# Splitting the scan's weight tiles on chip in every block, with no split copy in DRAM

### What is the reference?

```python
def hybrid_layer(x, c, w_ada, b_ada, w_in, ...):
    shift, scale, gate = jnp.split(jax.nn.silu(c) @ w_ada + b_ada, 3, axis=-1)
    h = standardize(x) * (1.0 + scale[:, None, :]) + shift[:, None, :]
    q, k, v, g_attn, z, xbc, dt_raw, g_merge = split_columns(h @ w_in, IN_WIDTHS)
    ...
    y_attn = sliding_window_sink_attention(q, k, v, sinks) * jax.nn.silu(g_attn)
    y_ssd = mamba2_ssd_branch(z, xbc, dt_raw, ...)   # conv, SiLU, chunked scan
    mixed = g_a * (y_attn @ w_br_attn) + g_s * (y_ssd @ w_br_ssd)
    res = DEEPNORM_ALPHA * x + gate[:, None, :] * (mixed @ w_out)
    return standardize(res) * ln_g + ln_b
```

### What was edited?

The stores of the split scan tiles in block 0 are gone, and so are their space in `w_parts` and the waits on them. In blocks 1 to 3 the 20 tiles of each block are loaded as in block 0, 512 KB into `w_raw`, and split by ScalarE and GpSimd. The tiles of k, v, q and gate go as before.

```diff
 def ready_split(l):
-    key = LOADS[l]
-    return key in PRE or key[0] == "x" and key[1] > 0 and key[2:] in KEPT
+    return LOADS[l] in PRE
...
             def load(l):
...
                     sp.wait_ge(*s.at(at))
-                    if stores_of_slot(l - SLOTS):
-                        sp.wait_ge(*w_stored[l % SLOTS].at(stores_of_slot(l - SLOTS)))
                 if ready_split(l):
-                    if LOADS[l] in PRE:
-                        i = PRE.index(LOADS[l])
-                        sp.wait_ge(*pre_stored[i % PRE_SLOTS].at(2 * (i // PRE_SLOTS) + 2))
-                    else:
-                        first = LOAD[("x", 0) + LOADS[l][2:]]
-                        sp.wait_ge(*w_stored[first % SLOTS].at(stores_of_slot(first)))
+                    i = PRE.index(LOADS[l])
+                    sp.wait_ge(*pre_stored[i % PRE_SLOTS].at(2 * (i // PRE_SLOTS) + 2))
...
-            def store(l):
-                if l < 0 or LOADS[l][0] != "x" or LOADS[l][1] > 0:
-                    return
-                sp.wait_ge(*lo_ready.at(SPLIT[l] + 1))
-                for part, of in enumerate((w_hi, w_lo)):
-                    sp.dma_start(w_parts[KEPT[LOADS[l][2:]], part], of[:, l % SLOTS, :].bitcast(F32)
-                                 ).then_inc(*w_stored[l % SLOTS].done())
...
             for l in range(1, NL):
-                store(l - STORE_LAG)
                 load(l)
```

More of the change, by code:

```diff
@@ L158 @@
 SLOTS, AHEAD, UBANKS, CONVS = 5, 3, 4, 3
-KEPT = {key[2:]: n for n, key in enumerate(k for k in LOADS if k[0] == "x" and k[1] == 0)}
 PRE = [("k",), ("v",)] + [(kind, kv, j) for kv in range(KV) for kind in ("q", "gate") for j in range(4)]
@@ L172, in ready_split @@
 def ready_split(l):
-    key = LOADS[l]
-    return key in PRE or key[0] == "x" and key[1] > 0 and key[2:] in KEPT
-def kept(l):
-    return len(KEPT) + PRE.index(LOADS[l]) if LOADS[l] in PRE else KEPT[LOADS[l][2:]]
+    return LOADS[l] in PRE
 SPLITS = [l for l in range(NL) if not ready_split(l)]
@@ L185 @@
 LANDED = [sum(2 if ready_split(i) else 1 for i in range(l % SLOTS, l + 1, SLOTS)) for l in range(NL)]
-STORE_LAG = 3
-def stores_of_slot(l):
-    return sum(2 for i in range(l % SLOTS, l + 1, SLOTS) if LOADS[i][0] == "x" and LOADS[i][1] == 0)
 ADA_ACT = ((0, 1, 2, 4),) * 3 + ((0, 1, 2),)
@@ L365, in program @@
         cs_dram = nc.dram_tensor("cs_dram", [NH, OWN], F32, kind="Internal").ap()
-        w_parts = nc.dram_tensor("w_parts", [len(KEPT) + len(PRE), 2, P, KT * P], F32, kind="Internal").ap()
+        w_parts = nc.dram_tensor("w_parts", [len(PRE), 2, P, KT * P], F32, kind="Internal").ap()
         def par(name, n=None, m=None):
@@ L428, in program @@
         pre_stored = [Signal(f"pre_stored{n}", 16) for n in range(PRE_SLOTS)]
-        w_stored = [Signal(f"w_stored{n}", 16) for n in range(SLOTS)]
         csb_landed = [Signal(f"csb_landed{n}", 16) for n in range(2)]
@@ L512, in load @@
                     sp.wait_ge(*s.at(at))
-                    if stores_of_slot(l - SLOTS):
-                        sp.wait_ge(*w_stored[l % SLOTS].at(stores_of_slot(l - SLOTS)))
                 if ready_split(l):
-                    if LOADS[l] in PRE:
-                        i = PRE.index(LOADS[l])
-                        sp.wait_ge(*pre_stored[i % PRE_SLOTS].at(2 * (i // PRE_SLOTS) + 2))
-                    else:
-                        first = LOAD[("x", 0) + LOADS[l][2:]]
-                        sp.wait_ge(*w_stored[first % SLOTS].at(stores_of_slot(first)))
+                    i = PRE.index(LOADS[l])
+                    sp.wait_ge(*pre_stored[i % PRE_SLOTS].at(2 * (i // PRE_SLOTS) + 2))
                     for part, to in enumerate((w_hi, w_lo)):
-                        sp.dma_start(to[:, l % SLOTS, :].bitcast(F32), w_parts[kept(l), part]
+                        sp.dma_start(to[:, l % SLOTS, :].bitcast(F32), w_parts[i, part]
                                      ).then_inc(*w_landed[l % SLOTS].done())
@@ L539, in pre_store @@
                 for part, of in enumerate((pre_hi, pre_lo)):
-                    sp.dma_start(w_parts[len(KEPT) + i, part], of[:, s, :].bitcast(F32)).then_inc(*pre_stored[s].done())
-            def store(l):
-                if l < 0 or LOADS[l][0] != "x" or LOADS[l][1] > 0:
-                    return
-                sp.wait_ge(*lo_ready.at(SPLIT[l] + 1))
-                for part, of in enumerate((w_hi, w_lo)):
-                    sp.dma_start(w_parts[KEPT[LOADS[l][2:]], part], of[:, l % SLOTS, :].bitcast(F32)
-                                 ).then_inc(*w_stored[l % SLOTS].done())
+                    sp.dma_start(w_parts[i, part], of[:, s, :].bitcast(F32)).then_inc(*pre_stored[s].done())
             sp.dma_start(prm[:, :], params).then_inc(prm_landed, 16)
```

### What did one profiled run look like?

One profiled execution on the slowest core, in us unless ns is written; L12 is line 12 of the kernel. 1 busy time (PEld: TensorE's weight loads), 2 busy tenths in 40 slices (PEclk: granted clock), 3 DMA queues, 4 the chain that ended last, 5 costly groups with the idle time before them and its releaser, 6 DMA issues.

```text
span 939.1 us, 13346 instructions; the slowest of 8 cores (929.1 to 939.1 us)
## 1 busy us (share of the span) xinstructions
PE 874.3 (93%) x4888; PEld 738.8 (79%) x4888; DVE 614.3 (65%) x1164; ACT 390.5 (42%) x711; POOL 376.2 (40%) x211
## 2 busy tenths in 40 slices
PE   0378999999999999999999999999999999899995
PEld 0357877877877877877877898888888799899995
DVE  4876785558766768776666733774775764745744
ACT  2446744443433442433442443433524523535551
POOL 1653775412224412223310573361561551534672
PEclk9678999999999999999999999999999999999998
DMA  9889966599986798886745456365464469486461
GB/s 263 270 259 329 287 216 230 158 281 319 304 262 228 246 296 310 304 287 222 233 148 181 136 177 227 115 188 191 134 206 155 146 204 313 146 265 214 130 224 45
DMA packets 63376, 207.63 MB, mean 221 GB/s; under 512 B 6192, under 2 KB 15696, under 8 KB 61776
## 3 DMA queue, kind: packets, MB, share of 16 engines
q1 hardware_dynamic: 54944, 202.56, 66.4%
q10 hardware_dynamic: 8368, 4.23, 1.7%
HBM read 165.83 MB, written 40.93 MB: 220 GB/s over the span
## 4 chain that ended last, share of the span: by engine, by line
PE 82%; DVE 8%; DMA 5%; ACT 2%; issue 2%; POOL 1%; SPq 1%; DVEq 0%; ACTq 0%
PE ubank L634 21%; PE ubank L636 20%; PE ubank L635 20%; PE bank_o L703 5%; DMA w_raw<-w_tiles 4%; PE bank_x L689 3%; PE ubank L735 2%; PE ubank L733 2%; PE ubank L734 2%; PE bank_y L801 1%; DVE th L1346 1%; DMA xn<-x 1%; PE bank_y L604 1%; DVE conv L1474 1%; PE bank_o L796 1%
## 5 line engine op out<-in xcount | busy, mean ns | idle before, releaser
L634 PE MATMUL ubank<-h_hi,w_hi 128*128 128x512 f32 (+3 forms) x944 | 347.1, 368 | 1.8 <-DVE conv L1509 1.5
L636 PE MATMUL ubank<-h_hi,w_lo 128*128 128x512 f32 (+3 forms) x944 | 336.9, 357 | 0.0
L635 PE MATMUL ubank<-h_lo,w_hi 128*128 128x512 f32 (+3 forms) x944 | 336.1, 356 | 0.0
L1908 POOL TENSOR_TENSOR w_lo<-w_raw,w_hi 128x1024 fp32r<-128x1024 f32 x88 | 210.6, 2404 | 262.3 <-ACT w_hi L960 262.2
L634 PEld LDWEIGHTS ubank<-h_hi,w_hi 128*128 128x128 f32 x944 | 178.7, 189 | 28.6 <-issue 3.1
L635 PEld LDWEIGHTS ubank<-h_lo,w_hi 128*128 128x128 f32 x944 | 178.9, 189 | 25.9 <-issue 2.6
L636 PEld LDWEIGHTS ubank<-h_hi,w_lo 128*128 128x128 f32 x944 | 178.5, 189 | 26.2
L1474 DVE SCALAR_TENSOR_TENSOR conv<-ubank,prm,conv 128x509 f32<-128x509 f32 (+2 forms) x192 | 143.7, 749 | 38.2 <-ACT hist L1115 31.9
L1110 ACT ACTIVATE conv<-ubank,prm 128x512 f32<-128x512 f32 x64 | 49.8, 778 | 206.3 <-PE ubank L636 206.3
L1918 POOL TENSOR_TENSOR pre_lo<-pre_raw,pre_hi 128x1024 fp32r<-128x1024 f32 x18 | 43.3, 2407 | 148.6 <-ACT pre_hi L969 148.6
L960 ACT ACTIVATE w_hi<-w_raw 128x1024 fp32r<-128x1024 f32 x88 | 92.1, 1054 | 25.1 <-DMA w_raw<-w_tiles 16.1
(11 more groups left out here) (239 smaller groups left out, 1317.1 us busy)
## 6 DMA issues: line engine op xcount, KB each, us to landing
w_raw<-w_tiles SPq DMA_DIRECT2D x88, 512.0 KB, 3.9
w_hi<-w_parts SPq DMA_DIRECT2D x78, 512.0 KB, 5.9
w_lo<-w_parts SPq DMA_DIRECT2D x78, 512.0 KB, 7.1
ada_w<-w_ada SPq DMA_DIRECT2D x12, 1024.0 KB, 17.4
w_parts<-w_hi SPq DMA_DIRECT2D x20, 512.0 KB, 4.0
w_parts<-w_lo SPq DMA_DIRECT2D x20, 512.0 KB, 5.5
pre_raw<-w_tiles SPq DMA_DIRECT2D x18, 512.0 KB, 5.3
w_parts<-pre_hi SPq DMA_DIRECT2D x18, 512.0 KB, 8.5
```

The source lines that it names most:

```text
L634: pe.matmul(out_ap, a_hi, m_hi, start=first, stop=False)
L635: pe.matmul(out_ap, a_hi, m_lo, start=False, stop=False)
L636: return pe.matmul(out_ap, a_lo, m_hi, start=False, stop=last)
L1908: pool.tensor_tensor(w_lo[:, l % SLOTS, 0:n], w_raw[:, l % SLOTS, 0:n], w_hi[:, l % SLOTS, 0:n].bitcast(F32), ALU.subtract).then_inc(*lo_r ...
```

### What were the times without the change?

| | before |
|---|---|
| time, median of 3 runs | 940.24 us (939.12 to 940.92) |
| profiled execution: its time; span of its slowest core | 940.87 us; 939.1 us (core 4) |
| spans of cores 0 to 7 | 930.2, 938.0, 938.8, 930.1, 939.1, 932.6, 929.1, 937.7 us |
| mean granted clock of cores 0 to 7 | 0.994, 0.979, 0.976, 0.994, 0.976, 0.996, 0.997, 0.977 |
| PE / DVE / ACT / POOL busy, core 4 | 93% / 65% / 42% / 40% |
| moved by DMA, core 4 | 207.63 MB, mean 221 GB/s |
| loads of `w_raw` | 88 of 512 KB, median 3.9 us to landing |
| loads of `w_hi`, `w_lo` from `w_parts` | 78 each of 512 KB, 5.9 and 7.1 us |
| stores from `w_hi`, `w_lo` | 20 each of 512 KB, 4.0 and 5.5 us |
| `pre_raw` to `pre_lo` on POOL | 18, mean 2407 ns |

### Faster or slower?

Run time went up by 1.8%.

| | before | after |
|---|---|---|
| time, median of 4 runs | 939.68 us (938.5 to 940.92) | 957.43 us (956.3 to 958.3, and one of 974.06) |
| ratio after / before | | 1.0185 (95% interval 1.0162 to 1.0208) |
| profiled span, slowest core | 939.1 us (core 4) | 957.9 us (core 3) |
| busy PE / DVE / ACT / POOL | 93 / 65 / 42 / 40% | 92 / 68 / 47 / 55% |
| moved by DMA | 207.63 MB | 155.19 MB |

The kernel became 1.85% slower, about 18 us, where 5.5 us less had been forecast. Executions in which one die ran at a lower clock than the other, such as that of 974.06 us, are left out of every ratio. All rows of after come from a further profile of the same kernel.

The account below looks back on a forecast made before the run. TensorE was taken as the limit from block 0 to the end of block 3. A gain of 3.0 + about 2.5 = 5.5 us on the slow cores, bounded by the others at 930 us, gave 934.7 us, range 931 to 941.

Parts of the forecast that it names:

- off the path: Blocks 1 to 3: the 60 extra splits cost GpSimd 144 us and ScalarE 63 us, without making TensorE wait.
- The arithmetic of busy time: Per group of five tiles, GpSimd would rise from 11.4 to about 23.4 busy of 38.4 us, ScalarE from 13.4 to 18.6.
- The gain at the start: Start of block 0: without stores a weight load lands earlier, saving 3.0 us of wait and about 2.5 us of clock.
- The strongest other side: Block 3: each of 20 added splits delays TensorE by 0.5 us; 10 us come, 5.5 go: 945 us; slower 0.12.

### Why was the prediction wrong?

**Measured and forecast.** Loading the scan's weight tiles unsplit and splitting them in every block took the kernel from 939.7 to 957.4 us, ratio 1.0185 (1.0162 to 1.0208). Forecast were 934.7 us, in a range of 931 to 941.

**The main cause.** GpSimd's 60 additional subtractions, 2.4 us each, shut VectorE out for as long as they ran, and TensorE waited for VectorE. A VectorE operation with two tensor inputs in SBUF did not proceed while a GpSimd operation was reading SBUF; a 128x3 addition that takes 0.16 us alone took up to 2.34 us, ending within 0.02 us of GpSimd. In block 3 of the kernel before the same addition took 0.16 us while GpSimd had nothing to do. TensorE's waits on VectorE from 200 to 780 us rose from 1.8 to 13.9 us. With only these subtractions cut from 1024 to 32 columns, and ScalarE's copies and the halved loads left as after the change, the kernel took 938.7 us, 0.9966 of the kernel before: the whole loss was gone. With the subtractions in full and only the 128x3 addition rewritten to read one SBUF tensor, the ratio was 1.0093, half of the loss back. With memsets in place of the subtractions, which hold GpSimd for about as long (148 us in all instead of 144) and read nothing, the time was 946.9 us and the additions were down from 473 to 219 ns in the mean; for the 8 us that stayed the traces show one-input operations that the memsets delay as well, and edge products delayed by GpSimd's other reading operations. The Trainium skill says the same in "SBUF — State Buffer", section "Who interferes with whom": "A DVE instruction with two SBUF inputs contends with a GpSimd instruction that reads SBUF, not with one that only writes it". The traces agree: 2.34 us under a subtraction, 0.14 us under a memset.

**The step that failed.** The prediction called the extra splits "off the path", since in block 0, where tiles are split on chip, TensorE did not wait, and since GpSimd would have had time to spare (23.4 of 38.4 us). The arithmetic of busy time was right: GpSimd has 88 us in the 149 us of block 1's stretch. What failed is the comparison. Block 0 has no edge to take over from an earlier block: in the kernel before the edge products begin at 215.3 us and the 128x3 additions at 216.7 us, with block 1. So block 0 showed GpSimd at work where VectorE's short two-input operations were missing, and blocks 1 to 3 showed those operations where GpSimd was mostly idle; the change put the two together. Neither busy shares nor a block that splits but has other work beside it could show that. Single rows of the kernel before could: at 326.64 us such an addition took 1.30 us, beside a GpSimd subtraction of 1.30 us that began at 326.62. The prediction priced GpSimd's time, and never asked what VectorE could not do during it.

**What the loss is made of.** 2.7 us are gained until about 220 us, 8.1 us lost over the next block, 6.1 us until the second group of block 3, 3.7 us in the next two groups, 3.6 us to the end; the last figure lies within what one kernel shows from core to core there (208.5 to 215.5 us). Not all is idle time: of the 8.1 us TensorE is idle for 4.3, and its granted clock is 0.98 over the stretch where it had been 1.00. It was 0.66 from 360 to 365 us, right after 5 us in which TensorE was busy for only 2.5, so some work ran under the full 2.4 GHz.

**The gain at the start.** The prediction said that the stores delay a weight load that leaves at 61.6 us and lands 18 us later, that this costs TensorE 3.0 us of waiting and up to 2.5 us of clock, and that their removal gives back 5.5 us on the slower cores, those of about 938 us. The mechanism is right: in the kernel after, the chain no longer passes through that load, and with GpSimd's additional subtractions cut to 32 columns and the stores of block 0 put back, the load again left at 61.2 us, landed 18.3 us later, and TensorE waited 3.3 us. The size was off. With the subtractions cut, so that only the start's gain remains, 2.9 us are left (938.7 against 941.6 us), and with the stores back as well 0.3 us (939.3 against 939.6 us), with intervals that overlap. The wait shrinks from 3.0 to 1.2 us rather than to nothing, for then a chain through VectorE, the decay weights and the first convolution sets the same start; and the clock between 80 and 90 us is 0.83 instead of 0.73, still not full. From these rows and those of the next 10 us (0.93 before, 1.00 after), an estimate: TensorE's busy time at less than full clock lost 7.0 x 0.27 + 10 x 0.07 = 2.6 us before and 8.85 x 0.17 = 1.5 us after. So the wait gave back 1.8 of 3.0 us and the clock 1.1 of 2.5. The faster cores gained nothing: they reached block 1 at 215 us before, and no core did before 216.1 us with the subtractions cut. Why isn't shown.

**The strongest other side.** The prediction named block 3 and the in-order queues of GpSimd and ScalarE, with 945 us. Such in-order delays were not it: with ScalarE's copies alone nothing was lost, and TensorE's direct waits on GpSimd are 0.3 us. ScalarE has a part, though: with its extra copies cut to 32 columns and GpSimd's subtractions in full, a core at a clock of 0.992 showed 64.8 us a group in block 3 instead of 66.6. There the 128x3 addition fell between two subtractions and took 0.16 us. So the moment at which ScalarE's copy lets a subtraction start decides whether it meets the addition. That run's time, 969.6 us, was set by cores at a lower clock and says nothing of the change.

### What carries over to other kernels?

Before work is moved to GpSimd, list the VectorE operations that will run beside it and look at where their inputs lie; a stretch that already has GpSimd busy is only a precedent if VectorE does the same there. The sign to look for is a tiny VectorE operation whose mean is far above its shortest (473 against 146 ns here), ending with a GpSimd row. If the move must be made, the small two-input operations on the path can be rewritten with a per-partition scalar: three 128x1 operations took 0.46 us where one 128x3 took 2.34 us.

### What did the runs show of the hardware that had not been expected?

- Three columns are enough to stall as long as GpSimd's whole instruction lasts: 0.16 us became 2.34 us.
- A one-input VectorE `TENSOR_SCALAR` of 128x512 in float32, from SBUF to SBUF, was held up by GpSimd's memset too: a pair took 1.67 us instead of 0.88. The 128x1 form was not held up in the place looked at, even by a subtraction that reads (three in 0.46 us). The Trainium skill, in "SBUF — State Buffer", section "Who interferes with whom", counts `tensor_scalar` among the operations that can enter a mode with two ports and then contend with GpSimd; the 128x512 rows agree.
- Waits of TensorE cost more than their own length: 8.1 us of delay in one block with 4.3 us of idle time, and a granted clock of 0.66 from 360 to 365 us, right after a wait of 2.6 us.
